# Bias tables of the dilated heads made during the odd projection, and dilated units in another order of query tiles

**Profiler page.** The page is one execution under the profiler, slowest core; times in us unless marked ns, Lnnn a source line. Parts: engine busy times, 40 slices in busy tenths (PEclk is TensorE's granted clock), DMA queues, the critical chain, the costliest instruction groups (busy, mean ns, idle before and its releaser), DMA issues.

```text
span 2044.9 us, 23551 instructions
## 1 busy us (share of the span) xinstructions
PE 1973.1 (96%) x9751; PEld 1326.2 (65%) x9751; DVE 919.3 (45%) x1387; ACT 712.1 (35%) x1184; POOL 13.9 (1%) x28
## 2 busy tenths in 40 slices
PE   6999999999999899998999999999998899999999
PEld 4745543333333267767788887877786568888787
DVE  4364132211211145574366665336456447666433
ACT  4354211111111141574333333234443544333323
POOL 1000000000000000000000000000000000000000
PEclk9999999999999999999999999999998999999999
DMA  9359269999999951401133333231121014323221
GB/s 328 131 210 285 93 258 428 427 428 427 429 426 429 427 156 39 138 1 33 50 103 103 87 99 102 83 103 63 62 83 42 1 49 117 103 83 103 92 74 42
DMA packets 167165, 344.40 MB, mean 168 GB/s; under 512 B 19755, under 2 KB 142235, under 8 KB 151571
## 3 DMA queue, kind: packets, MB, share of 16 engines
q1 hardware_dynamic: 165907, 340.91, 45.7%
q0 software_dynamic: 944, 1.91, 0.4%
q10 hardware_dynamic: 208, 0.07, 0.0%
HBM read 340.76 MB, written 2.11 MB: 168 GB/s over the span
## 4 chain that ended last, share of the span: by engine, by line
PE 87%; DMA 7%; DVE 4%; ACT 2%; issue 1%; SPq 0%; DVEq 0%; ACTq 0%
PE bank L2042 22%; PE bank L1289 13%; PE bank L2059 12%; PE bank L1857 10%; PE bank L1876 4%; PE bank L1767 3%; PE bank L834 2%; PE bank L1241 2%; PE bank L878 2%; PE bank L855 2%; DMA norm_area<-in_w_down 2%; DMA ring<-in_w_up 2%; DMA const<-in_w_up 2%; PE bank L1229 1%; PE bank L1826 1%; DMA ring<-in_w_ada 1%
## 5 line engine op out<-in xcount | busy, mean ns | idle before, releaser
L548 DVE TENSOR_TENSOR ring_low<-ring,w_high 128x2048 fp32r<-128x2048 f32 (+1 forms) x87 | 198.4, 2282 | 114.7 <-ACT w_high L541 114.5
L2042 PE MATMUL bank<-h_high,ring_low 128*128 128x512 f32 x640 | 249.8, 390 | 0.0
L541 ACT ACTIVATE w_high<-ring 128x2048 fp32r<-128x2048 f32 (+1 forms) x87 | 165.4, 1903 | 232.2 <-PE bank L2042 174.0
L2042 PE MATMUL bank<-low_ff,w_high 128*128 128x512 f32 x608 | 238.4, 392 | 0.0
L2042 PE MATMUL bank<-h_high,w_high 128*128 128x512 f32 x608 | 236.5, 389 | 0.0
L2059 PE MATMUL bank<-ff_split,w_high 128*128 128x512 f32 x704 | 222.5, 396 | 1.6 <-DVE work L2722 1.6
L2059 PEld LDWEIGHTS bank<-ff_split,w_high 128*128 128x128 f32 x704 | 132.3, 188 | 35.8 <-DVE work L2722 2.4
L2059 PE MATMUL bank<-ff_split,ring_low 128*128 128x512 f32 x352 | 139.2, 396 | 0.0
L2042 PEld LDWEIGHTS bank<-h_high,ring_low 128*128 128x128 f32 x640 | 120.3, 188 | 26.5
L2042 PEld LDWEIGHTS bank<-h_high,w_high 128*128 128x128 f32 x608 | 114.1, 188 | 25.2
L2042 PEld LDWEIGHTS bank<-low_ff,w_high 128*128 128x128 f32 x608 | 114.1, 188 | 24.5
(11 more groups left out here) (413 smaller groups left out, 3353.5 us busy)
## 6 DMA issues: line engine op xcount, KB each, us to landing
ring<-in_ffn_w_up SPq DMA_DIRECT2D x88, 512.0 KB, 5.2
ring<-in_w_up SPq DMA_DIRECT2D x16, 2048.0 KB, 23.8
ring<-in_w_down SPq DMA_DIRECT2D x12, 2048.0 KB, 27.1
ring<-in_ffn_w_down SPq DMA_DIRECT2D x22, 1024.0 KB, 4.9
ring<-in_w_ada SPq DMA_DIRECT2D x18, 1024.0 KB, 7.5
moe_high<-in_w_gate SPq DMA_DIRECT2D x8, 2048.0 KB, 22.8
const<-in_w_up SPq DMA_DIRECT2D x8, 2048.0 KB, 22.8
work<-in_w_gate SPq DMA_DIRECT2D x8, 2048.0 KB, 23.1
```

What stands on the lines that cost most here:

```text
L541: act.activation(high_of(n, words), slab_view(g)[:, 0:words], ACT.Copy).then_inc(sem("split_high"), 1)
L548: dve.tensor_tensor(ring_low[:, slot_of(g), 0:words], slab_view(g)[:, 0:words], high_of(n, words).bitcast(F32), ALU.subtract).then_inc(sem ...
L2042: mm = pe.matmul(bank[n % 6][:, :], st[k], mv[k], start=(k == 0), stop=(k == len(st) - 1))
```

**Starting point.**

| | us |
|---|---|
| time, median of 3 runs (lowest, highest) | 2044.47 (2042.63, 2044.83) |
| the profiled execution: time | 2046.65 |
| the profiled execution: span of the profile | 2044.9 |
| TensorE busy in the span | 1973.1 (96%) |
| VectorE busy | 919.3 (45%) |
| ScalarE busy | 712.1 (35%) |
| bias tables, 12 instructions of L2785: 415 ns for the 256 wide, 684 ns for the 512 wide | 1555.3 to 1582.4, in two groups |

**Task.**

```python
DIL_CONFIGS = ((128, 1), (512, 4), (2048, 16))

def dilated_attention(q, k, v, slopes):      # q: b, group, head, s, d
    ...
        for g, (w, dil) in enumerate(DIL_CONFIGS):
            steps = np.arange(w // dil + 1) * dil      # keys at distance 0, dil, ..., w
            ...
            s = (jnp.einsum('bhqd,bhqnd->bhqn', qblk[:, g], kg) * scale
                 - slopes[g][:, None, None] * steps_f[None, None, :])
            s = jnp.where(valid, s, -jnp.inf)
            m = jnp.max(s, axis=-1, keepdims=True)
            e = jnp.exp(s - m)
            den = jnp.sum(e, axis=-1, keepdims=True)
            outs.append(einsum(e / den, vg)); lses.append((m + jnp.log(den))[..., 0])
        wts = jax.nn.softmax(jnp.stack(lses, axis=0), axis=0)
        o = jnp.einsum('gbhq,gbhqd->bhqd', wts, jnp.stack(outs, axis=0))

def odd_mixer(h, w_in, w_out):
    cq, ck, cv, sq, sk, sv = split_cols(h @ w_in, ODD_SPLITS)
    ...
    return jnp.concatenate([heads_last(o_dil), heads_last(o_sb)], axis=-1) @ w_out
```

**Patch.** All twelve tables are made inside the loop over the projection's tiles, after tiles 20 to 25 and 29 to 31, as six tables of each pair in a place of their own. The second pair's go into a weight slot that no later slab uses, but for one, which goes into the place of stick-breaking values; the first pair's go where the queries, the keys and some values of the stick-breaking heads lay. The tables' values are the same as before. The attention loop of VectorE has no table step any more, and both pairs take the query tiles in the order 0, 3, 1, 2.

```diff
--- before.py
+++ after.py
@@ -370,7 +370,7 @@
         DIL_W = 10 * P
         DIL_AT = [0, 2 * P, 6 * P]
         s3 = a.take(2, 2, DIL_W)
-        bias3 = Area().take(2, DIL_W)
+        bias3_at = Area().take(5, S), Area(5 * S).take(S)
         pt3 = [[spare[:, 0:DIL_W], spare[:, DIL_W:2 * DIL_W]],
                [spare[:, 2 * DIL_W:3 * DIL_W], square[:, :, :].rearrange("p a b -> p (a b)")[:, 0:DIL_W]]]
         spread_rec = root[:, 0:2 * P].rearrange("p (u w) -> p u w", u=2)
@@ -739,17 +739,25 @@
                 seg = [(half(dq, r)[:, h, P * i:P * i + P], half(dk, r)[:, h, 0:w], (dbias[:, h, S - w:S], 0)) for r in range(2)]
                 vals = [[dv[:, k, DIFF_V * h:DIFF_V * h + DIFF_V]] for k in range(i + 1)]
                 even_units.append(Unit("minus", [(seg, w)], vals, ymix[:, 4 + h, P * i:P * i + P], h))
+        def dil_table(pair, r, g):
+            w = 2 * P if g == 0 else S
+            if pair == 1 and (r, g) == (1, 2):
+                return bias3_at[1]
+            x = ring[:, LOW_SLOT, :] if pair else bias3_at[0].rearrange("p a b -> p (a b)")
+            return x[:, DIL_W * r + DIL_AT[g]:DIL_W * r + DIL_AT[g] + w]
+
+        CAUSAL_ORDER = (0, 3, 1, 2)
         dil_units = []
         for p in range(DIL_H // 2):
-            for i in range(TT):
+            for i in CAUSAL_ORDER:
                 segs, vals = [], []
                 for g in range(3):
                     heads = [g * DIL_H + 2 * p + r for r in range(2)]
                     k0 = max(0, i - 1) if g == 0 else 0
                     w = P * (i + 1 - k0)
-                    b0 = DIL_AT[g] + (2 * P if g == 0 else S) - w
+                    b0 = (2 * P if g == 0 else S) - w
                     segs.append(([(half(q3, hd)[:, hd // 2, P * i:P * i + P], half(k3, hd)[:, hd // 2, P * k0:P * (i + 1)],
-                                   bias3[:, hd % 2, b0:b0 + w]) for hd in heads], w))
+                                   dil_table(p, hd % 2, g)[:, b0:b0 + w]) for hd in heads], w))
                     vals += [[v3[:, k, HD * hd:HD * hd + HD] for hd in heads] for k in range(k0, i + 1)]
                 dil_units.append(Unit("late", segs, vals, ymix[:, p, P * i:P * i + P], p))
 
@@ -1368,6 +1376,8 @@
         SB_SCORES_AT = [5, 10, 14, 18]
         SB_AFTER_AT = [9, 13, 17, 23]
         SB_VALUES_AT = [11, 15, 19, 28]
+        DIL_TABLES = {20: [(1, 0, 0)], 21: [(1, 0, 1)], 22: [(1, 0, 2)], 23: [(1, 1, 0)], 25: [(1, 1, 1)],
+                      29: [(0, 0, 0), (0, 1, 0), (1, 1, 2)], 30: [(0, 0, 1), (0, 1, 1)], 31: [(0, 0, 2), (0, 1, 2)]}
         SB_KEEP_AT = [7, 11, 15, 19]
         SB_LOW_AT = [8, 12, 16, 21]
         SB_SUM_AT = [9, 13, 17, 24]
@@ -2757,6 +2767,13 @@
             low_x_dve(dve, "odpre", low_od, lambda k: col("od_pre_g_2", k))
             split_dve(dve, OD_SPLIT + 2)
             dve.wait_ge(*wide_step("odpre", "kept"))
+            dsl = slopes(3 * DIL_H)
+
+            def dil_part(pair, r, g):
+                w = 2 * P if g == 0 else S
+                link(dve.scalar_tensor_tensor(dil_table(pair, r, g), rel[:, S - w:S], dsl[g * DIL_H + 2 * pair + r],
+                                              cst(f"dil{g}")[:, S - w:S], ALU.mult, ALU.add))
+
             for i, (o, m, w) in enumerate(odin_out):
                 if i == 4:
                     dve.wait_ge(*inverted("odpre"))
@@ -2773,20 +2790,10 @@
                     sb_sum_dve(dve, SB_SUM_AT.index(i))
                 if i in SB_WEIGHTS_AT:
                     sb_weights_dve(dve, SB_WEIGHTS_AT.index(i))
+                for x in DIL_TABLES.get(i, ()):
+                    dil_part(*x)
             dve.wait_ge(sem("odin_copied"), len(odin_out))
-            dsl = slopes(3 * DIL_H)
-
-            def dil_bias(u):
-                if u % TT == 0:
-                    for r in range(2):
-                        for g in range(3):
-                            w = 2 * P if g == 0 else S
-                            at = DIL_AT[g]
-                            b = dve.scalar_tensor_tensor(bias3[:, r, at:at + w], rel[:, S - w:S], dsl[g * DIL_H + 2 * (u // TT) + r],
-                                                         cst(f"dil{g}")[:, S - w:S], ALU.mult, ALU.add)
-                    link(b)
-
-            attention_dve(dve, mark, DIL_A, dil_bias)
+            attention_dve(dve, mark, DIL_A)
             for n in range(2):
                 split_dve(dve, UP_SPLIT[1] + n)
             add_normed_dve(dve, "odpost", out_odd, lambda k: col("od_post_g_2", k))
```

**Predicted.** TensorE, busy nearly everywhere, waits on VectorE between the odd projection and the output projection. Start 1.8 us plus second group 2.83 make 4.6; with the order's 2, 6.6 us gained: 2037.9 us, range 2034.5 to 2041.8.

**Effect.** Change in run time: -0.26%.

The changed kernel takes 2040.89 us (median; 2037.33 to 2044.39) beside 2045.48 us (2042.63 to 2049.29) for the kernel before in the same comparison. The ratio is 0.9974, 95% interval 0.9966 to 0.9981: faster by 0.26%, 4.6 us by the medians.

The account below looks back on a forecast made before the run.

Parts of the forecast that it names:

- the order's 2 us: At the end, a last unit of query tile 2 instead of 3 leaves less work in the open: 2 us net, an estimate.
- the tables' own time: Tables moved under the projection: about 1.8 us gained at the start and 2.83 ahead of unit 4, together 4.6 us.
- the clock: TensorE, granted 0.50 after the idle start, was named the strongest way to the other side; the shorter idle stretch spoke against it.
- The tables ahead of unit 0: Between the last projection copy and unit 0: 1.4 of 3.2 us of tables stay, so the start gains about 1.8 us.
- The two long tables behind the last tile: Behind tile 31, after the last copy, they have no tile to hide under: 1.4 us stay ahead of unit 0.
- Tables behind tiles 20 to 30 cost nothing: In the projection, VectorE waits 2.34 us before a value tile; at most three tables, about 1.5 us, fit there at no cost.
- The tables ahead of unit 4: Ahead of the second group of units, the tables leave the chain of waits and their whole 2.83 us is gained.
- four fifths as long: Last unit, tile 2 against 3: row maximum 2.29 us against 2.82; score copies, exponents and transposes said to be four fifths.
- The wide unit put second: The wide unit, run second, has less work beside it; no size of its own, counted inside the order's 2 us net.
- The way to lose: Widest unit in the 0.50 clock stretch after the start: about 7 us longer would lose the 4.6 us, giving 2047 us.
- Nothing later takes it back: Behind the attention units, the feed-forward part is paced by TensorE, so nothing of the 6.6 us is taken back.

**Why the prediction was right on the whole, and which steps of it failed.**

The main cause of the gain is that the bias tables left the way between the projection and the dilated units. With the tables moved alone and the old order kept, the kernel took 2039.54 us beside 2046.56 (ratio 0.9967, 0.9955 to 0.9980). In its trace the stretch from the start of the last projection copy to the start of the last dilated output was 6.92 us shorter (73.64 to 66.72); with the whole change it was 6.68 us shorter (73.64 to 66.96). The measured 2040.89 us lies in the forecast range of 2034.5 to 2041.8, 4.6 us below the kernel before where 6.6 us were forecast. That the stretch came out so close to 6.6 us is luck, for three terms of that sum were wrong and made up for each other: the order's 2 us did not come, the tables' own time gave 3.9 us instead of 4.6, and the clock, which stood in the sum with nothing, gave about 3.0.

The eight units are called 0 to 7 here in the order in which they run; the first four belong to the first pair of heads.

- *The tables ahead of unit 0: 1.8 us forecast.* Right: the first score copy came 3.72 us after the last projection copy before and 1.85 us after it with the change. The two long tables behind the last tile stayed in the open (1.31 us of the chain), as said.
- *Tables behind tiles 20 to 30 cost nothing.* Right: VectorE still waited 0.89 and 1.02 us for TensorE before the last two tiles. From the copy that starts at 1505.04 us in the kernel before to the last copy it took 49.75 us there, and 49.82 with the tables in between.
- *The tables ahead of unit 4: 2.83 us forecast.* Right as a step, too large as a gain. With the tables moved alone, the time from unit 3's scores to unit 4's fell from 9.63 to 6.64 us, but TensorE then worked only 1.66 of the next 3.10 us, since unit 3's exponents on ScalarE, which had run beside the tables, came into the open. From unit 4 to the end it took 44.87 us, 0.99 more than the 43.88 us of a run that kept the tables in place and had the full clock behind them (next point). By their own time the tables were thus worth 1.88 + 2.99 - 0.99 = 3.9 us in these traces.
- *The clock: in the sum with nothing, named only as the way to lose.* This term was missing, and it went the other way. In the kernel before, TensorE was granted 0.50 of its clock, the 1.2 GHz level, after a wait at the start in which it worked 0.72 of 3.50 us, and on the mean 0.64 over 9.6 us after the second wait, in which it worked 0.28 of 3.20 us. With unread products put into both waits, and the tables left where they were, both places ran at full clock, the stretch fell from 73.64 to 69.83 us, and the kernel took 2043.53 us beside 2046.56 (0.9987, 0.9978 to 0.9996). Moving the tables alone got 3.0 of these 3.8 us: 0.86 at the start (units 0 to 3 in 13.37 us instead of 14.23), where the clock still fell to 0.50 for 4.8 us, and 2.18 behind the second wait (46.06 less 43.88), where it no longer fell. At the start four traces line up: units 0 to 3 in the old order took 14.23, 13.37, 12.96 and 12.59 us with about 10, 7, 3 and 0 us at the lower level. The two in the middle are kernels that run the same instructions there, so part of the size is chance. Over all runs the granted clock has a mean of 0.986 in the kernel before (21 runs), 0.989 with the tables moved alone (5), and 0.990 both with the unread products (11) and with the whole change (15). The Trainium skill says ("TensorE: Matmul & The Clock Gate", Part 1: The HAM clock gate) that TensorE's clock is gated by how busy it has lately been and is seen at two levels, 1.2 and 2.4 GHz. The trace agrees: cut into slices of half a microsecond the stretch shows 0.50 or 1.00, but for the few slices in which it changes, so that 0.64 is a mean over both.
- *The order: 2 us net forecast.* This failed: the tables with the old order gave 66.72 us and with the new order 66.96. With the new order in the second pair alone the stretch was 64.30 us (2037.09 us beside 2045.78, ratio 0.9958, 0.9946 to 0.9970); in the first pair alone 67.49 (2040.70 us beside 2045.78). So the narrower last unit is ahead by 2.4 us in these traces, but not all of that is its own. 0.4 us lie ahead of the second pair, where the kernels run the same instructions and the clock fell for less time. About 1.0 is the clock behind the start of unit 7, granted 0.69 in a part of the trace with the old order; where it did not fall, with the same last unit, unit 7 to the end took 24.18 us instead of 25.21. It fell there in three of the four traces that end on the widest unit and in none of the three that end on the narrower one, so how much of this 1.0 is due to the order stays open. About 1 us is left for the shorter unit itself. The prediction took it for four fifths as long throughout; in the kernel before, its row maximum and the number of its transposes are, but its score copies took 2.80 us beside 3.27 and one exponent 1.15 beside 1.36.
- *The wide unit put second: inside the 2 us net.* This was the term that was far too low. With the order in the first pair as well, 2.7 us are lost again. With it in the first pair alone 0.8 us are lost, in a trace that was spared the fall of the clock near the end, so some 1.8 us without that. TensorE stood for 3.02 us before the third score segment of unit 2, while VectorE worked through the wide unit. It then had to wait for the wide unit's exponents on ScalarE, and so came late to unit 3's scores, for which VectorE waited 3.79 us; during that wait TensorE itself worked 4.30 of 4.50 us, at a granted 0.78. The prediction named this ("less work beside it").
- *The way to lose: the widest unit at half clock.* It came in part. In the changed kernel the clock was at 0.50 under the wide unit's scores and again under its transposes, about 7 us in all. With the tables moved and the old order it was about 7 us too, so the order did not lengthen the time at the lower level.
- *Nothing later takes it back.* Right: from the last dilated output to the end it took 416.5 us before and 416.4 with the change.

With the order alone the stretch was 2.99 us shorter in the trace, but the time did not measurably move (0.9995, 0.9986 to 1.0004). In that trace the clock did not fall behind the second tables either, so part of what the order spares there the moved tables spare as well; and unit 4 started 2.56 us later than before.

What stays open: the split between clock and chain in microseconds rests on one trace of each kernel, though the mean clock of all runs points the same way. The intervals of the whole change (0.9966 to 0.9981) and of the tables alone (0.9955 to 0.9980) cannot be told apart, nor can those of the tables alone and of the tables with the order in the second pair (0.9946 to 0.9970), so by the times it is not shown that the order is worth anything there.

**What to carry to other kernels.**

Work of VectorE that depends on no late result belongs under a stretch that TensorE paces; look for waits of VectorE there that are longer than the piece, and cut the piece to fit. A wait taken from TensorE can be worth more than its length, because the clock behind it may come back, and less, because another engine's work was running in its shade: read the granted clock behind the wait and the engines beside it. An order of units is judged at each place where the pipeline fills and drains; here the same order shortened the trace by 2.4 us in the last pair, in part through the clock, and cost 2.7 us when the first pair had it too. The kernel with the new order in the second pair alone had the lowest ratio of all (0.9958).

**What the runs showed of the hardware.**

Products that nobody reads, six of 256 columns in each of two waits, made the kernel faster by 0.13% (0.9987, 0.9978 to 0.9996) though they took no other work away; the granted clock behind both waits was 1.00. The fall of the clock at the start stayed when the wait before it was cut from 3.5 to 1.9 us (with the tables moved alone TensorE worked 0.71 of 1.90 us, and was granted 0.86 and then 0.50 behind it), while none was seen behind a stretch in which it worked 1.66 of 3.10 us. The same instructions do not always meet the same clock: at the wait of the last unit TensorE worked 1.09 us of some 3.5 in the kernel before and with the tables moved alone, and the clock then fell (0.69 over the next 5.5 us), while behind the same work in the kernel with the order in the first pair alone it stayed at 1.00. The times of the kernel before spread from 2042.6 to 2049.3 us over its runs, and the longer ones were granted less clock: 0.985 on the mean in the run of 2049.3 us, 0.989 in one of 2043.6; no run here shows what lowers it.
